# Input projection of a two-layer gated-scan mixer: column tiles in pairs by seven half products in place of eight

## What was changed

Two column tiles of 128 (B of 1024 x 256) and the two halves of the tokens (A of 1024 x 1024, cut into four quarters) are multiplied by Winograd's form of Strassen's scheme: seven products of half depth (four matmuls of depth 128, 512 columns) in place of eight, twelve pairs per layer. The four sums of hT are made once per layer by VectorE into tiles that attention uses later; the four sums of each pair's weights are made by GpSimd. ScalarE reads products 1 and 2, VectorE adds products 6, 5, 7, 3 and 4 to what was kept; products 2, 3 and 4 are accumulated onto a bank that has been read. Where a function follows (silu, sigmoid, scale, the second copy of the keys, the rope's crossed copy), ScalarE applies it to the added result in SBUF. The token gates (G0 to G3) and the turned queries and keys of heads 0 and 1 are written to DRAM and loaded again after the last product that needs the sums of hT. The stores of `y` go from GpSimd's queue to SyncE's, and a reciprocal is split into halves. The products are laid into the schedule anew.

```diff
+SCAN_PAIRS = (("k0", "q0"), ("v0", "v1"), ("g0", "g1"), ("q1", "A0"), ("f1", "b1"), ("v2", "v3"), ("q2", "A1"), ("g2", "A2"),
+              ("f2", "b2"), ("G0", "G1"), ("g3", "A3"), ("G2", "G3"))
+SEVEN = ("1", "6", "2", "5", "7", "3", "4")
+RESULT = {"2": (0, 0), "7": (1, 1), "3": (1, 0), "4": (0, 1)}
...
-    head = halves("a0", "f0", "b0", "k0", "q0")
-    turns = [(f"A{n}", f) for n in range(4) for f in range(2)]
-    between = (singles("v0", "v1", "g0", "g1"), singles("v2", "g2", "G2", "v3"),
-               [[b] for b in turns])
-    at_end = ((halves("G0"), halves("q1") + [("G1", 0)]), (halves("q2"), [("G3", 0)]), ([("g3", 0)], [("g3", 1)]))
-    after_out = ((halves("f1"), halves("b1")), (halves("f2", "b2"),), ((),))
-    after_norm = ([("G1", 1)], [("G3", 1)], [])
+    counts = [("head", 7)]
     for u in range(NU):
+        counts += [(("before", u), 2 if u else 1)] + [((u, v), 1 if (u, v) == (0, 0) else 2) for v in range(LEVELS + 1)]
+        counts += [(("keys", u), 1), (("gap", u), 0 if u else 2), (("states", u), 2), (("out", u), 7 if u < NU - 1 else 0)]
...
     def gpsimd(pool):
-        for u, vt_ in fin:
-            y_done.wait(pool, (u, vt_))
-            pool.dma_start(y_dram[units[u]["yt"][vt_]], yo).then_inc(s_yo, 16)
+        for p in range(NP):
...
+            if p:
+                made.wait(pool, (p - 1, "5"))
+            V.tensor_tensor(t1, b12, b11, ALU.subtract).then_inc(w_sums.sem, 1)
+            w_sums.wait(pool, (p, "t1"))
+            V.tensor_tensor(t2, b22, t1, ALU.subtract).then_inc(w_sums.sem, 1)
+            V.tensor_tensor(b12, b22, b12, ALU.subtract).then_inc(w_sums.sem, 1)
+            made.wait(pool, (p, "2"))
+            w_sums.wait(pool, (p, "t2"))
+            V.tensor_tensor(b21, b21, t2, ALU.subtract).then_inc(w_sums.sem, 1)
...
+        def multiply(m, part=None):
+            p, n = products[m]
+            if part != 1:
+                if m >= 2:
+                    taken(pe, m - 2)
...
+            out, w = pb[m % 2], weights_of(p, n)
+            onto = n in ("2", "3", "4")
+            if SCAN_PAIRS[p][0][0] in "vG":
+                for i in ((0,), range(1, 4))[part] if part is not None else range(4):
+                    h = rows_of(n, i * P, P)
+                    for k in range(KT // 2):
+                        last = nc.tensor.matmul(out[:, i * P:(i + 1) * P], h(k), w[:, k, :], ...)
             else:
+                h = rows_of(n, 0, HALF)
+                for k in (range(2), range(2, KT // 2))[part] if part is not None else range(KT // 2):
+                    last = nc.tensor.matmul(out[:], w[:, k, :], h(k), start=(not onto and k == 0), ...)
...
                 if un["heads"] == 4:
-                    for f in range(2):
-                        four_scores(u, v, f)
-                        project(between[u][v][0], f)
+                    mine = slots_of[u, v]
+                    four_scores(u, v, 0)
+                    multiply(mine[0], 0)
+                    four_scores(u, v, 1)
+                    multiply(mine[0], 1)
+                    for m in mine[1:]:
+                        multiply(m)
                     continue
...
+        V.tensor_tensor(s1, a21, a22, ALU.add).then_inc(s_sums, 1)
+        dve.wait_ge(s_sums, 1)
+        V.tensor_tensor(s2, s1, a11, ALU.subtract).then_inc(s_sums, 1)
+        V.tensor_tensor(s3, a11, a21, ALU.subtract).then_inc(s_sums, 1)
+        dve.wait_ge(s_sums, 2)
+        V.tensor_tensor(s4, a12, s2, ALU.subtract).then_inc(s_sums, 1)
...
+        def combine(m):
+            p, n = products[m]
+            if n in ("1", "2"):
+                return
+            made.wait(dve, (p, n))
...
+            V.tensor_tensor(to, first, src, ALU.add).then_inc(dve_taken.sem, 1)
...
             for v in range(1, LEVELS + 1):
                 for g in range(NG[u] // 2):
                     copy_scores(u, v, g)
                 step(u, v)
+                combine(slots_of[u, v][0])
                 for g in range(NG[u] // 2, NG[u]):
                     copy_scores(u, v, g)
-                if u == NU - 1:
-                    turned(v - 1)
+                combine(slots_of[u, v][1])
+                for m in slots_of[u, v - 1]:
+                    if m in turns:
+                        turned(m)
...
+        for h in range(2):
+            for w in range(2):
+                spilled(f"A{2 * h + w}")
+            sp.dma_start(qk[:, h], qk_dram[:, h]).then_inc(s_qk[h], 16)
+        for h in range(2):
+            spilled(f"G{h}")
+            sp.dma_start(gt[:, h].rearrange("p t n -> p (t n)"), gt_dram[:, h]).then_inc(s_gt[h], 16)
```

More of the change, by code:

```diff
@@ L239 @@
[L239 to L245, removed]
+SCAN_TILES = {"k0": GK, "q0": GQ, "v0": GV, "v1": GV + P, "g0": GG, "g1": GG + P, "q1": HQ, "f1": HZF, "b1": HZB, "v2": HI,
+              "v3": HI + P, "q2": HQ + P, "g2": HG, "f2": HZF + P, "b2": HZB + P, "g3": HG + P, "A0": DQ, "A1": DK, "A2": DQ + P,
+              "A3": DK + P, "G0": DG, "G1": DG + P, "G2": DG + 2 * P, "G3": DG + 3 * P}
@@ L258, in gated_scans @@
-    at_end = ((halves("G0"), halves("q1") + [("G1", 0)]), (halves("q2"), [("G3", 0)]), ([("g3", 0)], [("g3", 1)]))
-    after_out = ((halves("f1"), halves("b1")), (halves("f2", "b2"),), ((),))
-    after_norm = ([("G1", 1)], [("G3", 1)], [])
-    banks = list(head)
-    for u in range(NU):
-        for part in (*between[u], *at_end[u], *after_out[u], after_norm[u]):
-            banks += part
-    bank_no = {b: i for i, b in enumerate(banks)}
+    NP = len(SCAN_PAIRS)
+    products = [(p, n) for p in range(NP) for n in SEVEN]
@@ L267, in gated_scans @@
+    slots_of, at = {}, 0
+    for key, n in counts:
+        slots_of[key] = list(range(at, at + n))
+        at += n
+    assert at == len(products)
     take = Carved(space)
@@ L325, in half, with final @@
         return ap[:, f * HALF:(f + 1) * HALF]
+    def final(u):
+        return [k for k in fin if k[0] == u][-1]
     def slot_free(pe, *k):
@@ L352, in crossed, with rows_of, weights_of @@
                        [[SHARED, count], [2 * B, n // (2 * B)], [(second - first) * SEQ + B, 2], [1, B]])
+    def rows_of(n, at, width):
+        if n in "5673":
+            return lambda k: sums["5673".index(n)][:, k, at:at + width]
+        i, h = {"1": (0, 0), "2": (0, 1), "4": (1, 1)}[n]
+        return lambda k: hT[:, 4 * h + k, i * HALF + at:i * HALF + at + width]
+    tile = lambda p, j, h: wt[:, 2 * (p % 2) + j, 4 * h:4 * h + 4]
+    def weights_of(p, n):
+        if n in "56":
+            return tw[:, "56".index(n)]
+        return tile(p, *{"1": (0, 0), "2": (0, 1), "3": (1, 1), "7": (1, 0), "4": (0, 1)}[n])
@@ L354, in sync, with taken, stage_free @@
+    def taken(eng, m):
+        p, n = products[m]
+        (act_taken if n in ("1", "2") else dve_taken).wait(eng, (p, n))
+    def stage_free(eng, m):
+        if use_of[m]:
+            eng.wait_ge(s_sp[place_of[m]], 16 * use_of[m])
     def sync(sp):
         sp.dma_start(wa[:], wa2(l)).then_inc(s_wa, 16)
[L356 to L359, removed]
@@ L361, in gpsimd, with load, spill @@
-    def gpsimd(pool):
-        for u, vt_ in fin:
-            y_done.wait(pool, (u, vt_))
-            pool.dma_start(y_dram[units[u]["yt"][vt_]], yo).then_inc(s_yo, 16)
+        def load(p):
+            made.wait(sp, (p - 2, "4"))
+            for j, name in enumerate(SCAN_PAIRS[p]):
+                sp.dma_start(wt[:, 2 * (p % 2) + j], w_in(l, SCAN_TILES[name], P)).then_inc(s_w[2 * (p % 2) + j], 16)
+        def spill(m):
+            name, f = result(m)
+            if name[0] == "A":
+                sp.wait_ge(s_rc, turns.index(m) + 1)
+                h, w = divmod(int(name[1]), 2)
+                to = half(qk_dram[:, h, w], f)
+            else:
+                if products[m][1] == "2":
+                    act_taken.wait(sp, products[m])
+                else:
+                    posted.wait(sp, products[m])
+                to = half(gt_dram[:, int(name[1])], f)
+            sp.dma_start(to, stage(m)).then_inc(s_sp[place_of[m]], 16)
@@ new lines, in store, with spilled, loads, spills @@
+        def store(u, vt):
+            y_done.wait(sp, (u, vt))
+            sp.dma_start(y_dram[units[u]["yt"][vt]], yo).then_inc(s_yo, 16)
+        def spilled(name):
+            for m in staged:
+                if result(m)[0] == name:
+                    sp.wait_ge(s_sp[place_of[m]], 16 * (use_of[m] + 1))
+        def loads(*ps):
+            for p in ps:
+                load(p)
+        def spills(*names_):
+            for name, f in names_:
+                spill(made_by[name, f])
+        loads(2, 3, 4, 5)
@@ new lines, in sync @@
+        store(0, 0)
+        load(6)
+        store(0, 1)
+        spills(("A0", 1), ("A0", 0))
+        load(7)
+        load(8)
+        spills(("A1", 1), ("A1", 0))
+        load(9)
+        store(1, 0)
+        load(10)
+        spills(("A2", 1), ("A2", 0), ("G0", 0), ("G1", 1), ("G1", 0))
+        load(11)
```

(224 more changed lines are left out.)

260 lines of the change are left out of this document (152 added, 108 removed).

## The program it belongs to

```python
for layer in range(DEPTH):                       # DEPTH = 2
    h = rms_norm(x, norm_pre[layer])
    proj = h @ w_in[layer]                       # 1024 x 1024 by 1024 x IN_W
    (gq, gk, gv, gg, gaf, gab, dq, dk, dv, dg, hq, hzf, hzb, hi, hg) = jnp.split(proj, offs, axis=-1)
    y_a = gla_branch(gq, gk, gv, gg, gaf, gab, ...)      # gated scan, 4 heads, both directions
    y_b = diff_branch(dq, dk, dv, dg, ..., pos)          # attention, 4 heads, with rope
    y_c = hgrn_branch(hq, hzf, hzb, hi, hg, ...)         # gated scan, 4 heads, both directions
    y = jnp.concatenate([y_a, y_b, y_c], axis=-1) @ w_out[layer]
    x = x + rms_norm(y, norm_post[layer])
```

## Baseline

| what | value |
|---|---|
| timed runs, median (lowest to highest) | 2850.74 us (2850.69 to 2853.45) |
| span of the profiled execution | 2851.3 us |
| PE busy in the span | 2748.5 us, 96% |
| DVE busy in the span | 1310.5 us, 46% |
| ACT busy in the span | 856.9 us, 30% |
| POOL busy in the span | 257.6 us, 9% |
| granted TensorE clock, mean of the span | 0.988 |

### One profiled run, no edit

One profiled execution on the slowest core, in us unless ns is written; L12 is line 12 of the kernel. 1 busy time (PEld: TensorE's weight loads), 2 busy tenths in 40 slices (PEclk: granted clock), 3 DMA queues, 4 the chain that ended last, 5 costly groups with the idle time before them and its releaser, 6 DMA issues. The chain is left out here.

```text
span 2851.3 us, 34813 instructions
## 1 busy us (share of the span) xinstructions
PE 2748.5 (96%) x14130; PEld 1508.6 (53%) x14130; DVE 1310.5 (46%) x1939; ACT 856.9 (30%) x1312; POOL 257.6 (9%) x364
## 2 busy tenths in 40 slices
PE   8999999999999999999999999999998999999968
PEld 4576865456554576866456554444453333343333
DVE  2264527578532163617578534897243000101067
ACT  1412214457431412214466431426003000101033
POOL 0000000001121000000001121620001000000041
PEclk9999999999999999999999999999999999999989
DMA  4110201112022010201113012132328999999971
GB/s 139 32 25 21 53 16 38 38 38 104 30 73 84 25 31 23 53 15 38 38 38 104 30 63 88 44 124 83 128 81 351 421 421 404 412 421 420 409 287 59
DMA packets 141504, 377.83 MB, mean 133 GB/s; under 512 B 11552, under 2 KB 83104, under 8 KB 116640
## 3 DMA queue, kind: packets, MB, share of 16 engines
q1 hardware_dynamic: 128960, 330.49, 31.0%
q0 software_dynamic: 6768, 24.64, 2.3%
q10 hardware_dynamic: 5616, 20.45, 1.8%
HBM read 325.75 MB, written 49.81 MB: 132 GB/s over the span
## 5 line engine op out<-in xcount | busy, mean ns | idle before, releaser
L2651 PE MATMUL ex_p<-shared 128*32 128x512 f32 (+2 forms) x1728 | 324.6, 600 | 9.1 <-DMA shared<-in_w 8.0
L405 PE MATMUL u_gs_b<-shared 128*128 128x512 f32 x512 | 226.3, 597 | 0.0
L405 PE MATMUL v_gs_b<-shared 128*128 128x512 f32 x512 | 226.3, 597 | 0.0
L2651 PEld LDWEIGHTS ex_p<-shared 128*32 128x32 f32 (+2 forms) x1728 | 115.2, 130 | 202.5 <-issue 200.9
L1858 PE MATMUL mx_p<-shared 128*128 128x512 f32 x480 | 206.6, 593 | 2.4 <-PEq L1643 2.4
L2727 DVE TENSOR_TENSOR shared<-ex_p,shared 128x512 f32<-128x512 f32 x23 | 25.8, 1123 | 344.9 <-ACT shared L2705 344.9
L2674 PE MATMUL ex_py<-shared 128*32 128x512 f32 (+2 forms) x864 | 162.6, 594 | 0.9 <-ACT shared L2711 0.9
L405 PEld LDWEIGHTS v_gs_b<-shared 128*128 128x128 f32 x512 | 95.4, 190 | 113.4 <-issue 110.2
L405 PEld LDWEIGHTS u_gs_b<-shared 128*128 128x128 f32 x512 | 95.4, 190 | 113.4 <-issue 110.2
L1858 PEld LDWEIGHTS mx_p<-shared 128*128 128x128 f32 x480 | 91.2, 190 | 117.4 <-issue 117.4
L2239 PE MATMUL ex_py<-shared 128*128 128x512 f32 x256 | 114.7, 602 | 4.6 <-PEq L3265 3.4
(11 more groups left out here) (501 smaller groups left out, 4309.7 us busy)
## 6 DMA issues: line engine op xcount, KB each, us to landing
shared<-in_w SPq DMA_DIRECT2D x192, 1024.0 KB, 22.5
shared<-in_w_in SPq DMA_DIRECT2D x64, 512.0 KB, 4.1
shared<-x_layers SPq DMA_DIRECT2D x30, 512.0 KB, 4.4
slot_results<-shared ACTq DMA_DIRECT2D x23, 512.0 KB, 7.9
shared<-in_x SPq DMA_DIRECT2D x16, 512.0 KB, 4.6
shared<-in_w_in SPq DMA_DIRECT2D x8, 1024.0 KB, 5.8
shared<-in_w_out SPq DMA_DIRECT2D x8, 1024.0 KB, 11.0
x_layers<-shared SPq DMA_DIRECT2D x16, 512.0 KB, 2.9
```

The lines of the kernel that those rows point to most:

```text
L405: last = nc.tensor.matmul(out[0:w, :], wt[:, n % SCAN_RING, k, 0:w], half(hT[:, k], f), start=(k == 0), stop=(k == KT - 1))
L2651: last = nc.tensor.matmul(ps[c:c + width, :], xT[:, b % 2, k, c:c + width], w13(n, j, k), start=(k == 0), stop=(k == KT - 1))
```

## Expected

TensorE was taken to set the time in both layers' scan stages: 2850.7 us less 86.3 us of projection work gives 2764, plus 22 us of charges 2786. It predicted 2788 us, between 2766 and 2822, with 0.92 for faster.

## Timing with the edit

The kernel now needs 2.5% less time.

The changed kernel takes 2782.29 us (2779.27 to 2784.47) where the kernel before takes 2851.2: a ratio of 0.9754, 95% interval 0.9742 to 0.9766, or 68.9 us less. The forecast was 2788 us, in a range of 2766 to 2822.

The account below looks back on a forecast made before the run.

Parts of the forecast that it names:

- The work: Input projection on TensorE: 84 half-depth products replace 48, 7/8 of the work, 302 us for 345.2, 43.2 us less per layer.
- VectorE's additions: Sixty 128x512 additions per layer at about 0.69 us, 42 us, mostly hidden in VectorE's room between its chains.
- the four sums ahead of them: VectorE's four sums of hT before the additions: about 9 us per layer, mostly hidden.
- The forecast's way to a slower kernel: Product, addition and next product into the same banks run serially: 102 us onto TensorE's path, 2866 us; slower given 0.06.
- The doubling levels of the first unit: VectorE waits only 1.12 us per level, additions enter, filler shrinks: about 0.5 us for each of seven levels, 4 us.
- Between units 0 and 1: TensorE arrives some 3.5 us earlier, but VectorE's norm, reciprocal, store, prepare chain is not shorter: 3 to 4 us.
- its 291.58 us: Time at which the forecast said the norm, reciprocal, store, prepare, reciprocal chain between units 0 and 1 ends.
- States and reloads: States' recurrence with less filler, and reloads of gates, queries and keys ahead of the attention: 2 to 5 us per layer.
- the charges: First unit's levels, step between units 0 and 1, states and reloads: about 11 us per layer, 22 us in all.
- The forecast's sum: 2764 us after the removed TensorE work, plus 22 us charged for three places: 2786 us.

## Afterwards

### Why the prediction was right, and which of its steps were off

The main cause is the TensorE work that was taken away. In both scan stages TensorE is nearly always busy before the change (415.7 of 418.3 us from the first scores to the attention of the first layer), so time leaves at the rate at which its work does: its busy time fell by 82.7 us, 12.2 us came back as idle time, and the profiled span is 70.5 us shorter (the medians differ by 68.9 us). Multiplying one product of each pair twice, so that there are eight again, with everything else of the change kept, brought 84.7 us back, 3.53 us for each of the 24 products. The kernel then stood at 2866.95 us, 13.7 above the one before. That is the price of the scheme; it would be worth nothing on a stage where TensorE has waits to spare.

Point by point:

- **The work, forecast as 7/8 of what it was, 86.3 us less.** The profile's rows give 345.2 - 304.1 = 41.1 us a layer, 82.2 in all: 4 us short. A matmul instruction of 512 columns took 0.444 us in place of 0.442 and one of 128 columns 0.117 in place of 0.116. The busy time is cut into more and shorter pieces: 64 of the former in one piece took 27.73 us in the kernel before (0.433 each), 8 alone take 3.60 (0.450). A plain 7/8 is a little too good.
- **VectorE's additions, forecast as mostly hidden, at 0.69 us each.** Right in size (60 in 40.9 us a layer) and in place; the four sums ahead of them took 11.2 us in place of about 9. With every addition made twice, the kernel took 15.1 us more for 79.2 us of VectorE's work. The forecast's way to a slower kernel, 2866 us with every addition on TensorE's path, needed VectorE to come late to its products; in the changed kernel it waited 66.4 us a layer for them.
- **The doubling levels of the first unit (the four-head scan), charged 4 us a layer** for the additions and for a filler between the halves of the scores that shrinks to a quarter of 3.5 us. Measured 1.9 us in four waits in the first layer, while a wait of 0.7 us that stood at the first scores before is gone. The charge was too large because the filler shrinks like that only for the pair v0, v1, whose results have tokens as rows (1.16 us ahead of the second half); the other form is cut two and two and leaves 1.98 us, and levels with it have no wait. Nor is the short filler the root: with that pair also cut in the middle, the waits came to 2.3 us, ahead of first halves instead, one for ScalarE's mixed keys (1.48 us) and one behind a VectorE operation that took 2.30 in place of 1.22 us beside GpSimd (0.81). The additions do weigh there: made twice, they raised the levels' waits from 1.9 to 4.6 us.
- **Between units 0 and 1, charged 3 to 4 us a layer to a chain of norm, reciprocal and store on VectorE that does not get shorter while TensorE comes earlier.** Measured 0.58 + 1.57 = 2.15 us, so the size was near, but by luck, as the reason failed. That chain alone makes no wait: with GpSimd's weight sums made two products later, both waits were gone in both layers. The sums had run beside VectorE just there: the last multiplication of the norm took 2.16 us in place of 1.23, and three operations of the rope 1.64 to 1.76 in place of 0.69. The forecast has no term for GpSimd's work, nor for the rope operations that the new order puts at this place (7.2 us on VectorE). Two smaller slips: its 291.58 us is the start of the chain's last operation, which ended at 292.81, and the chain's wait for the store fell from 4.59 to 2.17 us.
- **States and reloads, charged 2 to 5 us a layer.** The states took 0.3 us more than before. The reloads cost through a neighbour: the weights of the later heads' queries stood behind 3 MB of queries, keys and gates in the same queue, and TensorE waited 2.40 and 1.33 us for them, against 0.52 before. With these weights loaded ahead of the reloads, the wait was 0.52 again. Behind the wait of 2.40 us TensorE's next product took 8.80 us, against 7.13 before: the granted clock, 1.00 there before, was 0.57 from 500 to 504 us, so partly at the lower of its two levels (1.2 GHz). Behind the wait of 1.33 us it took 7.11.

So the charges came to 22 us and the new idle time to 12.2, while the work came out 4 us short. The forecast's sum, 2786 us, set right by both, gives 2780, near the profiled 2780.8: the two misses partly cancelled, which is luck, and the 2 us from 2786 to 2788 have no term behind them.

What stays open: what the moved stores and the halved reciprocals are worth alone, as only the 14 us of everything but the product were measured. Why the granted clock falls where it does is not shown either; the executions differ in this. In the profiled executions it fell in the second layer's attention in the changed kernel, and not with the weights loaded early and the even cut; this is 2.6 us of TensorE's busy time there. The latter kernel was faster by some 5 us more than its waits explain, and what else stands behind that is open.

### What to carry to other kernels

Where TensorE is busy all through a stage, a scheme that trades a product for additions pays what the product took, less the waits that it makes (84.7 and 14 us here), as long as each addition has a product's length of slack (here 3.5 us, two banks) and falls in gaps of its engine; check the fullest chain first, as here the first unit's levels. An idle engine isn't a free one: work given to GpSimd is paid by VectorE operations that read both operands from SBUF beside it, so it belongs beside stretches where VectorE waits or reads PSUM. And when results are written out and read back, look at what else stands in that queue.

### What the runs showed of the hardware

GpSimd and VectorE hinder each other when both subtract, add or multiply out of SBUF. A 128x512 operation of VectorE took 1.64 to 1.76 us in place of 0.69, GpSimd's 1.59 to 1.75 in place of 1.27. At the start of the scans, where VectorE makes the sums of hT, two of these took 3.24 and 3.35 us in place of 2.28, and GpSimd's sums beside them 3.27 and 3.32 in place of 1.27.

The rows look like taking turns, with the operation that started later waiting for the other to end. GpSimd's sum that started at 269.24 us took its usual 1.27, and VectorE's multiplication that started at 269.43 ended 1.08 us after it (1.23 us alone). The other way round, VectorE's operation that started at 130.17 us took its usual 1.22, and GpSimd's sum that started at 130.77 ended 1.14 us after it (1.27 alone).

An addition with one operand in PSUM was not hindered, nor was GpSimd beside it:

```profile
100.61 0.69 DVE L912 TENSOR_TENSOR shared<-shared,u_gs_b 128x512 f32<-128x512 f32 x1
```
```profile
100.75 1.28 POOL L486 TENSOR_TENSOR shared<-shared 128x512 f32<-128x512 f32 x1 [2.26 <-PE u_gs_b L549]
```

All sixty of these additions of the first layer took 0.67 to 0.70 us, wherever GpSimd was. The Trainium skill states this on its page "SBUF — State Buffer", section "Who interferes with whom": a VectorE instruction with two SBUF inputs contends with a GpSimd instruction that reads SBUF, and one with at most one SBUF input, outside the 2-port perf modes, does not. The trace agrees on both halves (1.64 to 1.76 us with both operands in SBUF, 0.69 us with one in PSUM).
